# The hand-over from attention to matrix memory: the last transposes, the first exponents, scores and keys in another order

### What is the reference?

```python
def _layer(x, mod, ...):
    ...
    z = h @ w_in
    attn = _attend(qa, keys, vals)
    ...
    hm, st_f, st_b = _mlstm_bidir(qm, km, vm, gm, st_fw, st_bw)
    fo = _fourier(fu)
    g_a, g_m, g_f = jnp.split(jax.nn.sigmoid(bg), 3, axis=-1)
    merged = g_a * (attn @ w_pa) + g_m * (hm @ w_pm) + g_f * (fo @ w_pf)
    ...

def step(carry, inp):                # the memory, chunk by chunk
    ...
    w = jnp.exp(dmat - mj[..., None])                      # exponents
    s = jnp.einsum('blhd,bshd->bhls', qc, kc) * w          # scores
    num = jnp.einsum('bhls,bshe->bhle', s, vc) + wi[..., None] * jnp.einsum('blhd,bhde->bhle', qc, C)
    ...
    C_new = decay[..., None, None] * C + jnp.einsum('bhs,bshd,bshe->bhde', wk, kc, vc)   # wk*kc: weighted keys
```

### What was edited?

The four `at` of the tail go to banks 4 and 5, the two `pf` stay on banks 6 and 7. TensorE's order after the last unit was `pf pf at at at at`, exponents(0), scores(0), exponents(1); it becomes `at at`, exponents(0), scores(0), `pf pf at at`, exponents(1). Exponents(0) wait for the last exponential of attention in place of the last normalised item. ScalarE does the weights of step 0 between the second and the third copy of an `at`. GpSimd waits for the key transposes before its first weighted keys, and only before step 1 for the last `at`.

```diff
-ON_BANK = {0: 0, 1: 0, 6: 0, 7: 0}
+ON_BANK = {0: 0, 1: 0, 4: 0, 5: 0, 6: 0, 7: 0}
...
-    tail, b = [], bank()
-    for k, args in [("pf", (n,)) for n in (NPART - 2, NPART - 1)] + [("at", (3, lt)) for lt in range(4)]:
-        tail.append(_side(l, k, args, b))
-        b = 13 - b
+    b = bank()
+    tail = [_side(l, "at", (3, lt), 4 + lt % 2) for lt in range(4)]
+    tail += [_side(l, "pf", (NPART - 2 + n,), (b, 13 - b)[n]) for n in range(2)]
...
     def sp_mcore(self, sp, l):
-        last = A_TAIL[l][-1]
+        last = A_TAIL[l][3]
         sp.wait_ge(self.s_full[last.bank], last.n + 1)
...
     def pool_mcore(self, pool, l):
-        for last in A_TAIL[l][-2:]:
-            pool.wait_ge(self.s_free[last.bank], last.n + 1)
+        for g in range(3):
+            kt = the(l, "kt", g)
+            pool.wait_ge(self.s_free[kt.bank], kt.n + 1)
...
         for i, st in enumerate(STEPS):
             n, b, m = NS * l + i, i % 2, IN0[i]
+            if i == 1:
+                last = A_TAIL[l][3]
+                pool.wait_ge(self.s_full[last.bank], last.n + 1)
...
     def pe_attention(self, pe, l):
-        for it in A_TAIL[l]:
-            self.pe_side(pe, l, it, None)
...
     def pe_mcore(self, pe, l):
         def values(i):
             if i >= 1:
                 pe.wait_ge(self.k_en, n)
+            else:
+                for last in at[2:]:
+                    pe.wait_ge(self.s_free[last.bank], last.n + 1)
...
-        pe.wait_ge(self.a_nm, len(AITEMS) * (l + 1))
+        at, pf = A_TAIL[l][:4], A_TAIL[l][4:]
+        for it in at[:2]:
+            self.pe_side(pe, l, it, None)
+        pe.wait_ge(self.a_ex, NU * (l + 1))
         pe.wait_ge(self.g_as, l + 1)
         exponents(0)
-        for last in A_TAIL[l][-2:]:
+        scores(0)
+        for it in pf + at[2:]:
+            self.pe_side(pe, l, it, None)
+        for last in pf:
             pe.wait_ge(self.s_free[last.bank], last.n + 1)
         pe.wait_ge(self.v_om, 12 * (l + 1))
         pe.wait_ge(self.vm_one, l + 1)
-        scores(0)
...
     def act_attention(self, act, l):
-        for it in A_TAIL[l]:
-            if it.kind != "pf":
-                self.act_side(act, l, it.kind, it)
...
     def act_mcore(self, act, l):
+        at = A_TAIL[l][:4]
+        for it in at[:2]:
+            self.act_side(act, l, "at", it)
         weights(0)
+        for it in at[2:]:
+            self.act_side(act, l, "at", it)
...
-        for it in A_TAIL[l]:
-            if it.kind == "pf":
-                self.dve_side(dve, l, "pf", it)
+        for it in A_TAIL[l][4:]:
+            self.dve_side(dve, l, "pf", it)
```

More of the change, by code:

```diff
@@ L555, in semaphores @@
         self.ada_ps, self.ada_ev, self.modd_set = sem("ada_ps"), sem("ada_ev"), sem("modd_set")
-        self.s_full, self.s_free = {b: sem("s_full%d" % b) for b in (0, 1, 6, 7)}, {b: sem("s_free%d" % b) for b in (0, 1, 6, 7)}
+        self.s_full, self.s_free = {b: sem("s_full%d" % b) for b in ON_BANK}, {b: sem("s_free%d" % b) for b in ON_BANK}
         self.n_sq, self.n_ps, self.n_ln = sem("n_sq"), sem("n_ps"), sem("n_ln")
```

### What did one profiled run look like?

One profiled execution on the slowest core, in us unless ns is written; L12 is line 12 of the kernel. 1 busy time (PEld: TensorE's weight loads), 2 busy tenths in 40 slices (PEclk: granted clock), 3 DMA queues, 4 the chain that ended last, 5 costly groups with the idle time before them and its releaser, 6 DMA issues.

```text
span 1820.6 us, 29621 instructions; the slowest of 8 cores (1808.8 to 1820.6 us)
## 1 busy us (share of the span) xinstructions
PE 1671.0 (92%) x10584; PEld 785.1 (43%) x10584; DVE 692.8 (38%) x1121; ACT 734.5 (40%) x1176; POOL 414.3 (23%) x443
## 2 busy tenths in 40 slices
PE   5687888899899999999998798898999999999999
PEld 4243434344444444444443343344444434444454
DVE  2573742345535221121228465333553531221111
ACT  4557766633426311111335676663342631111111
POOL 1281100036561011111016500003656101100100
PEclk8698999989999999999999999998999999999999
DMA  9936595881566199888171414158146529351812
GB/s 225 139 137 95 66 145 91 142 225 37 62 175 71 22 118 133 104 98 75 47 153 24 69 28 60 47 116 214 43 60 178 67 26 102 49 61 17 94 52 58
DMA packets 196957, 169.59 MB, mean 93 GB/s; under 512 B 57984, under 2 KB 184320, under 8 KB 194256
## 3 DMA queue, kind: packets, MB, share of 16 engines
q0 software_dynamic: 153072, 95.59, 43.2%
q1 hardware_dynamic: 43744, 72.11, 12.7%
HBM read 229.08 MB, written 34.19 MB: 145 GB/s over the span
## 4 chain that ended last, share of the span: by engine, by line
PE 80%; DVE 5%; issue 5%; ACT 5%; POOL 3%; DMA 1%; another core or an unknown queue 0%; DVEq 0%; ACTq 0%; SPq 0%; POOLq 0%
PE bank L1413 25%; PE bank L1441 13%; PE bank L1101 9%; PE bank L1386 4%; PE bank L1355 4%; PE bank L1116 3%; PE bank L1178 3%; PE bank L1192 3%; PE bank L1132 3%; PE bank L1124 3%; PE bank L1347 1%; PE bank L979 1%; DMA xtmp<-xin 1%; PE bank L985 1%; PE bank L1152 1%
## 5 line engine op out<-in xcount | busy, mean ns | idle before, releaser
L1413 PE MATMUL bank<-hT,wb 128*128 128x512 bf16 x2112 | 462.2, 381 | 6.7 <-DVE hid L2278 6.7
L1413 PEld LDWEIGHTS bank<-hT,wb 128*128 128x128 bf16 x2112 | 206.6, 98 | 257.5 <-issue 13.8
L1441 PE MATMUL bank<-hid,f2w 128*128 128x512 bf16 x1056 | 235.4, 379 | 1.0 <-DVE modT L1877 1.0
L2278 DVE TENSOR_TENSOR hid<-bank,fsl 128x512 bf16<-128x512 f32 x132 | 91.1, 692 | 365.7 <-ACT fsl L1817 365.7
L1817 ACT ACTIVATE fsl<-bank 128x512 bf16<-128x512 f32 x132 | 78.7, 598 | 372.8 <-PE bank L1413 371.9
L1599 ACT ACTIVATE PT<-bank 128x1024 bf16<-128x1024 f32 x176 | 180.4, 1025 | 85.2 <-PE bank L1178 84.5
L1101 PE MATMUL bank<-hT,wb 128*128 128x512 bf16 x768 | 191.8, 388 | 19.2 <-DVE gfb L2020 5.5
L1441 PEld LDWEIGHTS bank<-hid,f2w 128*128 128x128 bf16 x1056 | 103.3, 98 | 120.5 <-issue 1.0
L1494 ACT ACTIVATE nsq<-xT 128x512 bf16<-128x512 f32 x96 | 59.3, 629 | 143.1 <-DVE xT L2289 90.7
L1101 PEld LDWEIGHTS bank<-hT,wb 128*128 128x128 bf16 x768 | 70.1, 99 | 101.1 <-issue 30.5
L2289 DVE SCALAR_TENSOR_TENSOR xT<-bank,modT,xT 128x512 f32<-128x512 f32 x48 | 36.0, 751 | 196.5 <-PE bank L1441 196.5
(11 more groups left out here) (208 smaller groups left out, 2135.7 us busy)
## 6 DMA issues: line engine op xcount, KB each, us to landing
wb<-w_f POOLq DMA_DIRECT2D x44, 512.0 KB, 9.1
wb<-w_in POOLq DMA_DIRECT2D x20, 1024.0 KB, 13.7
wb<-w_ada POOLq DMA_DIRECT2D x20, 1024.0 KB, 15.3
xs<-xT SPq DMA_DIRECT2D x6, 2048.0 KB, 6.8
fsc<-gfb SPq DMA_DIRECT2D x48, 256.0 KB, 4.4
part<-fsc SPq DMA_DIRECT2D x8, 1536.0 KB, 11.6
xT<-xs SPq DMA_DIRECT2D x6, 2048.0 KB, 17.3
f2w<-w_f POOLq DMA_DIRECT2D x16, 704.0 KB, 16.7
```

The source lines that it names most:

```text
L1413: mm = pe.matmul(banks[(2 * i + gv) % 6][:], lhsT=wv[:, k, c0:c0 + 128], rhs=self.hT[:, nt, k, :], start=(k == 0), stop=(k == 7))
L1441: mm = pe.matmul(banks[FBANK[g % 5]][:], lhsT=self.f2w[j][:, k, :], rhs=self.hid[:, k, nt * 512:(nt + 1) * 512], start=(k == 0), stop=(k = ...
L2278: dve.tensor_tensor(out=self.hid[:, j, nt * 512:(nt + 1) * 512], in0=self.banks[(2 * i + 1) % 6][:], in1=self.fsl[i % 2][:], op=ALU.mult). ...
```

### How long did it take before?

| | |
|---|---|
| time, median of 3 runs | 1818.62 us (1817.13 to 1932.85) |
| the profiled execution, its time | 1822.17 us |
| its span on the core of the page | 1820.6 us |
| spans of the 8 cores | 1808.8 to 1820.6 us |
| granted TensorE clock of the 8 cores | 0.965 to 0.977 |
| TensorE busy | 1671.0 us (92%) |
| VectorE, ScalarE, GpSimd busy | 692.8, 734.5, 414.3 us |
| TensorE in the chain that ended last | 80% |

### What did the forecast say?

TensorE was taken to bound the kernel where the change acts, but with gaps. At most 5.4 us a layer won, 1.2 us lost again, 4.2 us kept: 8.4 us over two layers, 1818.6 to about 1810 us, range 1805 to 1817 us.

### What happened to the run time?

About level: a run takes 0.2% less time than it did.

The changed kernel takes 1816.07 us (median of 20 runs, 1813.31 at the lowest), the kernel before 1819.13 us (median of 20). The ratio is 0.998, with a 95% interval of 0.9972 to 0.9987: about 3.6 us less, real but under half of the 8.4 us forecast, and well within 2%.

What follows compares the result with a forecast made beforehand.

Steps and rivals of the forecast that it cites:

- the term for what would be lost again: At the hand-over to the memory: late projection weights and step 1's factors and keys take back 1.2 us a layer.
- The gaps between tail groups go, 2.5 us a layer: TensorE's tail: nearly all of four waits (0.51, 0.55, 0.56 us for banks, 0.91 us before exponents(1)) go, 2.5 us a layer.
- The full clock gives back 1.7 us on the gate group and 1.2 us on the exponents: After the gaps, if TensorE keeps full clock: first gate group gives back 1.7 us, exponents(1) about 1.2 us.
- The projection's weights may be late: Attention projection: weights requested at 370.25 us as before, perhaps late for a projection 5 us sooner; within the 1.2 us loss.
- The factors come at their old time, and step 1's keys behind them: Memory step 1: factors reach GpSimd at 386.95 us, load tied to last transpose, limiting TensorE's lead; within the 1.2 us loss.
- What is kept lasts to the end: Rest of the memory: it is otherwise TensorE's, so the 4.2 us kept a layer should last, 8.4 us for two layers.

### Why the time was as it was, and where the prediction went wrong

The forecast was 1810 us, 8.4 us less; measured were 1816.07 us against 1819.13, a ratio of 0.998, or about 3.6 us less. The direction was right, and the time lies within the range (1805 to 1817 us). The size of the gain was not: the term for what would be lost again was too small.

**Main cause.** The change lets TensorE reach the memory's first update 5.9 us sooner in each layer, but step 1 still begins when the factors by which its queries and the incoming state are weighted have landed, and their landing did not move. Their load is asked for when the last transpose of attention is done, 6.7 us after the last key copy before and 7.1 us afterwards, and is there at 15.6 and 15.5 us (means over the cores and both layers). In the kernel before VectorE read them at 17.5 us, so they had 1.9 us to spare. With VectorE's order as it is, that spare time is all that could be won, and it is what was won: 1.9 us a layer at step 3, 3.9 us in all. The other 4.0 us of the lead go between the first two updates, which lie 12.0 us apart in place of 8.1. The strongest evidence is the kernel before with only the transposes' banks changed. Its lead at the first update is 2.4 us instead of 5.9, its lead at step 3 the same 1.9 us, and its time the same, 1816.36 us, ratio 0.9981. It even asks for the factors sooner, 5.9 us after the key copy, and they are there at 15.7 us. The new order, the scores ahead of the Fourier groups, TensorE's full clock in the gate group: each is seen in the trace, and together they add nothing that shows beside intervals of about 2 us to either side. The keys weighted early add nothing to it either, as far as the trace goes: GpSimd finished them some 4.5 us before the update that reads them (1.19 us from 374.63 us, update at 380.37 us); this was argued from those rows and not run by itself.

**The gaps between tail groups go, 2.5 us a layer.** Right for three of the four: the waits of 0.51, 0.55 and 0.56 us are gone. The fourth, 0.91 us before exponents(1), stayed under another name, as 0.98 us for VectorE to empty the Fourier groups' banks. Exponents(1) still begin 3.3 us sooner, by two things that the forecast had not counted: exponents(0) and the scores, at the full clock throughout, take 2.01 us instead of 2.77, and the tail groups, closer together, about 1 us less.

**The full clock gives back 1.7 us on the gate group and 1.2 us on the exponents.** Right at the place: the gate group takes 1.90 us instead of 3.60, exponents(1) fill 1.72 us instead of 2.98, and the stretch from 377.3 to 386.8 us has a granted clock of 1.00 where the same stretch before had 0.51. On the mean core all of this makes 5.9 us at the first update against 5.4 us forecast.

**The projection's weights may be late.** They were, by 1.79 us on the slowest core of the profiled run, but this cost nothing. With the projection freed of that wait the first gate product came at 16.5 us instead of 16.4, and the kernel took 1819.23 us, a ratio of 0.9995 to the kernel before. The chain of waits of the changed kernel does run through these weights in the first layer. A second wait that ends later stands beside it, on VectorE.

**The factors come at their old time, and step 1's keys behind them.** This is the step that failed, in size and in route. For late weights and factors together the forecast took 1.2 us off and kept 4.2 us a layer: of the 5.9 us lead 4.0 were lost, and 1.9 kept. The route was given as GpSimd's keys. It is VectorE: the state product waits for the factors, and the first gate product, which frees TensorE's bank, stands behind it in program order. With the state product put behind the gate products, and no load moved, the first gate product came 1.8 us and step 3 1.1 us sooner while GpSimd waited as long as before. The trace of the kernel before could have told. On its slowest core GpSimd's queries began at 386.95 us, released by the factors, and VectorE, busy with nothing else, read them 1.4 us later, once the first state was there:

```profile
387.79 0.43 DVE L2184 COPY Cst<-bank 128x260 f32<-128x260 f32 x1 [5.80 <-PE bank L1269]
388.33 0.79 DVE L2163 TENSOR_TENSOR Ctmp<-Cst,wib 128x260 f32<-128x260 f32 x1
```

On that core anything beyond 1.4 us would be met by the load.

**What is kept lasts to the end.** Right. From step 3 of the memory to its last step both kernels take 65.92 us in the first layer, and the merge takes 45.2 us in both.

**Moving the load did not pay.** With step 1's factors loaded early the kernel took 1824.61 us, slower than before. Its four small loads stood ahead of a 1.5 MB load in SyncE's order and put that off by 2.8 us; behind it the DMA engines are full (shares of 0.96 to 1.01), and the projection's weights needed 16.3 us to land instead of 13.0. The same four loads behind the big one were not tried. With both waits taken away the lead at step 3 was 6.1 us a layer, but the factors of a later step took it back (5.95 us on one core), and the slowest core gained only 1.9 us. The hand-over is held by a row of loads that share full DMA engines, and each is close behind the one in front. What a lighter load of that stretch would bring was not tried either.

### What carries over to other kernels?

Before a gain on the busiest engine is counted, look at every load the next stage reads and note how long it has already landed when it is read: unless the load comes sooner too, the smallest of these times caps the gain, whatever is saved ahead of it, and the cap is in the trace of the kernel before (here 1.9 us a layer). Follow each late load through the in-order engines that wait for it, since an instruction standing behind the wait may hold the bank that the busy engine needs. Then try the smallest part of the change alone: here other banks for four groups of transposes did all that the whole change did.

### What did the runs show of the hardware?

Taking a short wait away can cost time. With the wait for the weights gone (2.0 us on the mean core), TensorE stood 2.85 us in one piece a little later on one core, its granted clock then fell to 0.50, and a gate group took 3.57 us instead of 1.89: step 1's update came 1.3 us later on the mean core.

Small loads cost the engine that issues them time, and what stands behind them waits. Four loads of 64 KB took SyncE 2.57 us to issue; the DMA engines' share in that stretch was 0.35 in place of 0.68, and a 1.5 MB load was asked for 2.8 us later. A 1 MB load whose own request had not moved then took 16.3 us to land in place of 13.0.

The spread of the cores decides what a gain is worth in the metric. The slowest and the fastest core are on average 8.7 and 9.6 us apart in the kernel before (on two chips), 8 us in the changed one (1814.1 and 1806.1 us on average), 12 us with the gate products first and 17 us with both waits gone. In the last the mean core gained 6.2 us and the slowest 1.9 us. The rows suggest that loads which land at different times on each core make this spread; no run tested it.
